# Gates and branch products of the first block with tokens on the output partitions

## What was changed

The gate and branch units hold activations still (128 tokens at a time) and move 512 weight columns, so that a result has tokens on the partitions. Two gate units (the two halves of the depth) now fill one pair of banks, instead of one bank for each unit. The bias of a gate lies along the free axis now; tables of it, 128 x 1024 for each gate, are fetched into the place of the gate by DMA, added to the product by the vector engine, and the scalar engine makes the sigmoid in place. The products of the branches and their sum keep the old form, on tokens-major tiles. The mixed sum is turned back by 16 transposes of 128 x 128 in each layer, in four steps called `merge`, ahead of the output product. The output units are worked in the order 0, 2, 1, 3, and the steps `x_ffn` 0 and 1 move from the middle of `out` 2 to that of `out` 3. The diff is cut; line numbers of the profile are those of the full files.

```diff
-           + [("out", i) for i in range(4)])
+           + [("out", i) for i in (0, 2, 1, 3)])
 NARROW_UP = 4
+BY_TOKEN = ("q", "w", "ga", "gb", "gc")
 
...
-        fills = 2 - 2 * i if kind in ("q", "w") else 2 if kind.startswith("br") else 0 if kind in ("down", "out") else 1
-        parts = 1 if kind == "up" else 1 + i if kind in ("q", "w") else 1 + i % 2 if kind == "out" else 4 if (kind, i) == ("down", FT // 2 - 1) else max(fills, 1)
-        reader = "act" if kind in ("rz", "ga", "gb", "gc") else "dve"
+        fills = 2 - 2 * (i % 2) if kind in BY_TOKEN else 2 if kind.startswith("br") else 0 if kind in ("down", "out") else 1
+        parts = 1 if kind == "up" else 1 + i % 2 if kind in BY_TOKEN or kind == "out" else 4 if (kind, i) == ("down", FT // 2 - 1) else max(fills, 1)
+        reader = "act" if kind == "rz" else "dve"
...
-    put(("ga", 0), ("chunk", 0), ("mask", 0), ("chunk", 1), ("mask", 1))
+    put(("ga", 0), ("gate_rows", 0), ("chunk", 0), ("mask", 0), ("chunk", 1), ("mask", 1))
     put(("ga", 1), ("chunk", 2), ("mask", 2), ("chunk", 3), ("mask", 3), ("blocks_out", 0), ("tok", 0), ("keys", 1), ("clear", 0),
         ("blocks_turn", 0))
-    put(("ga", 2), ("invert", 0), ("tok", 1), ("post", 0), ("post", 1))
+    put(("ga", 2), ("invert", 0), ("tok", 1), ("post", 0), ("post", 1), ("gate_rows", 1))
     put(("ga", 3), ("tok", 2))
     amid(("gb", 0), ("flip", 0))
...
+    amid(("gc", 0), ("gate_rows", 2))
     amid(("gc", 2), ("gn", 1))
     put(("gc", 2), ("gn", 2))
-    amid(("br2", 1), ("mix", 0))
-    put(("br2", 1), ("mix_low", 0))
-    amid(("out", 2), ("x_ffn", 0), ("x_ffn", 1))
+    amid(("br2", 1), ("merge", 0), ("merge", 1))
+    put(("out", 0), ("merge", 2), ("merge", 3))
+    amid(("out", 3), ("x_ffn", 0), ("x_ffn", 1))
...
+def gate_block(core, kind, n, m):
+
+    return by_token(core, GA_ if kind == "ga" else GB_, m)[:, BLOCK * n:BLOCK * n + BLOCK]
+
+
+def merge_bank(i):
+
+    used = [b for b, _, _ in PLAN_A[UA["br2", 1]][4]]
+    return 7 if i % 2 == 0 else [b for b in range(GEMM_BANKS) if b not in used][0]
...
         elif kind in ("ga", "gb", "gc"):
-            made(core, eng, rows, u)
-            g = "abc".index(kind[1])
-            if kind == "gc":
-                eng.wait_ge(*sem("summed").upto(4))
-            for k in range(2):
-                act(flat(core, (GA_ if g == 0 else GB_) + 2 * i + k), bank[banks[0][0]][:, k * T:k * T + T],
-                    ACT.Sigmoid, sem(f"act_emptied{banks[0][0]}") if k else None,
-                    bias=vec[:, VA["b_gate"] + 8 * g + 2 * i + k:][:, 0:1])
-        elif kind == "br2":
-            for k in range(i, 2):
-                mixed_high(2 * i + k)
+            if i % 2 == 0:
+                return
+            for m in range(2):
+                b, _, n = rows[u - 1][4][m]
+                eng.wait_ge(*sem(f"dve_emptied{b}").upto(n))
+                g = gate_block(core, kind, i // 2, m)
+                act(g, g, ACT.Sigmoid, sem("act_values"))
         elif kind == "up":
             ffn(i)
 
-    def mixed_high(n):
-        eng.wait_ge(*sem("summed").upto(4 + n + 1))
-        act(core.xh[:, 8 + 2 * n:][:, 0:2, :], core.a(GA_ + 2 * n, 2), ACT.Copy, sem("mix_high"))
+    def merge(i):
+        eng.wait_ge(*sem("outputs_turned").next(eng))
+        act(core.xh[:, 8 + 2 * i:][:, 0:2, :], heads(bank[merge_bank(i)], T), ACT.Copy, sem("mix_high"))
+
+    def gate_rows(g):
+
+        if g == 0:
+            eng.wait_ge(*sem("weighted").upto(4))
+        elif g == 1:
+            eng.wait_ge(*sem("outputs_turned").upto(2))
+        else:
+            eng.wait_ge(*sem("summed").upto(4))
+        eng.dma_start(by_token(core, GA_ if g == 0 else GB_, 1), core.dram["gate_rows"][int(stage[1]), g]).then_inc(
+            sem("weights_in").sem, 16)
 
...
+        elif kind in ("ga", "gb", "gc"):
+            if i % 2 == 0:
+                return
+            if i == 1:
+                eng.wait_ge(sem("weights_in").sem, 16 * (4 * int(stage[1]) + "abc".index(kind[1]) + 2))
+            for m in range(2):
+                b = rows[u - 1][4][m][0]
+                made(core, eng, rows, u, m)
+                did(tt(gate_block(core, kind, i // 2, m), bank[b][:], gate_block(core, kind, i // 2, 1), ALU.add),
+                    sem(f"dve_emptied{b}"))
         elif kind in ("br0", "br1", "br2"):
             g = int(kind[2])
-            for k in range(2):
-                at = 4 * i + 2 * k
-                src = flat(core, (GA_ if g == 0 else GB_) + at, 2)
-                if i == 0 and k == 0:
-                    emptied(core, eng, rows, UA["g" + "abc"[g], 3])
-                made(core, eng, rows, u, k)
-                did(tt(src, bank[banks[k][0]][:], src, ALU.mult), sem(f"dve_emptied{banks[k][0]}"))
+            for m in range(2):
+                b = banks[m][0]
+                src, total = (gate_block(core, name, i, m) for name in ("g" + "abc"[g], "ga"))
+                eng.wait_ge(*sem("act_values").upto(6 + 4 * g + 2 * i + m + 1))
+                made(core, eng, rows, u, m)
+                did(tt(src, bank[b][:], src, ALU.mult), sem(f"dve_emptied{b}"))
                 if g:
                     line.settled()
-                    did(tt(flat(core, GA_ + at, 2), flat(core, GA_ + at, 2), src, ALU.add), sem("summed"))
-                if g == 2 and i + k == 1:
-                    for at_ in ((0, 2) if i == 0 else (at,)):
-                        low(8 + at_, 2, core.a(GA_ + at_, 2), "mix_high", "mix_ready")
+                    did(tt(total, total, src, ALU.add), sem("summed"))
...
-    def mix_low(_):
-        low(14, 2, core.a(GA_ + 6, 2), "mix_high", "mix_ready")
+    def merge(i):
+        eng.wait_ge(*sem("mix_high").next(eng))
+        high = core.xh[:, 8 + 2 * i:][:, 0:2, :].bitcast(F32)
+        did(tt(core.xl[:, 8 + 2 * i:][:, 0:2, :], heads(bank[merge_bank(i)], T), high, ALU.subtract), sem("mix_ready"))
 
...
+    def branch_half(u, m):
+
+        kind, i, _, _, fills = rows[u]
+        bank, reader, _ = fills[m]
+        if m == 0:
+            eng.wait_ge(sem("slab_high").sem, first + u + 1)
+        banks.fill(bank, reader)
+        wh, wl = (w[(first + u) % PARTS][:].rearrange("p (k n) -> p k n", k=4) for w in (core.wh, core.wl))
+        gemm_tokens(core, eng, core.bank[bank][:], [lambda k=k: inputs[kind](i + m, k) for k in range(4)], m, wh, wl, True, True,
+                    None if m else first + u).then_inc(sem("products").sem, 1)
+
+    def branch_by_depth(u):
+
+        kind, i, _, _, fills = rows[u]
+        eng.wait_ge(sem("slab_split").sem, first + u + 1)
+        for b, reader, _ in fills:
+            banks.fill(b, reader)
+        wh, wl = (w[(first + u) % PARTS][:].rearrange("p (k n) -> p k n", k=4) for w in (core.wh, core.wl))
+        for k in range(4):
+            at = inputs[kind](i, k)
+            for m in range(2):
+                out, part = core.bank[fills[m][0]][:], slice(m * P, m * P + P)
+                eng.matmul(out, core.xh[:, at, part], wh[:, k, :], start=k == 0, stop=False, skip_group_check=True)
+                eng.matmul(out, core.xl[:, at, part], wh[:, k, :], start=False, stop=False, skip_group_check=True)
+                last = eng.matmul(out, core.xh[:, at, part], wl[:, k, :], start=False, stop=k == 3, skip_group_check=True)
+                if k == 3:
+                    last.then_inc(sem("products").sem, 1)
 
...
-        if i == 0:
+        later = i % 2
+        b = (rows[u - 1][4] if later else fills)[m][0]
+        if not later:
             banks.fill(b, "dve")
 
         def x_tile_(k):
-            at = k + 4 * i
+            at = k + 4 * later + 8 * kind.startswith("g")
             if kind == "w" and m == 0 and k % 2 == 0:
                 eng.wait_ge(*sem("x_ready").upto(at // 2 + 1))
             return at
 
         ats = [lambda k=k: x_tile_(k) for k in range(4)]
-        last = gemm_tokens(core, eng, bank[b][:], ats, m, wh, wl, i == 0, i == 1, None if m else first + u)
-        if m or i:
+        last = gemm_tokens(core, eng, bank[b][:], ats, m, wh, wl, not later, later == 1, None if m else first + u)
+        if m or later:
             last.then_inc(sem("products").sem, 1)
+
+    def merge(i):
+        eng.wait_ge(*sem("summed").upto(4 + 2 * (i // 2) + 2))
+        b = merge_bank(i)
+        banks.hold(b, "mix_ready", sem("mix_ready").upto(i + 1)[1])
+        for j in range(2):
+            for m in range(2):
+                ins = eng.transpose(bank[b][:, j * T + m * P:][:, 0:P], by_token(core, GA_, m)[:, T * i + P * j:][:, 0:P],
+                                    core.const("ident"))
+        ins.then_inc(sem("outputs_turned").sem, 1)
 
...
-                s = tiles(w[PAIRED] if kind == "br0" else w, [512 * i + P * j for j in range(4)])
+                s = rows_by_block(w[PAIRED] if kind == "br0" else w, 0, BLOCK * i)
```

(90 more changed lines are left out.)

## The computation

```python
proj = rms_norm(h, norm_mix[l]) @ w_in[l]
# ... three branches y_a (attention), y_b (short convolution), y_c (recurrence), each 256 x 512
branches = jnp.stack([y_a, y_b, y_c], axis=2)
up = jnp.einsum('bsgc,gcd->bsgd', branches, w_branch[l])
gates = jax.nn.sigmoid(gate_pre + b_gate[l]).reshape(bsz, seq, N_BRANCH, D_MODEL)
mixed = jnp.sum(gates * up, axis=2)
h = h + mixed @ w_out[l]
h = h + conv_glu_ffn(rms_norm(h, norm_ffn[l]), ffn_up[l], ffn_conv[l], ffn_down[l])
```

## Baseline

| what | before |
|---|---|
| time, median of 3 runs | 1649.46 us (1648.49 to 1649.52) |
| time of the profiled execution | 1648.83 us |
| its span | 1647.0 us |
| tensor engine busy (matmul) | 1632.9 us, 99% |
| vector engine busy | 1184.5 us, 72% |
| scalar engine busy | 971.8 us, 59% |
| read from memory | 266.51 MB, 163 GB/s over the span |

### Its profile

One profiled execution on the slowest core, in us unless ns is written; L12 is line 12 of the kernel. 1 busy time (PEld: TensorE's weight loads), 2 busy tenths in 40 slices (PEclk: granted clock), 3 DMA queues, 4 the chain that ended last, 5 costly groups with the idle time before them and its releaser, 6 DMA issues.

```text
span 1647.0 us, 27390 instructions
## 1 busy us (share of the span) xinstructions
PE 1632.9 (99%) x11188; PEld 1417.7 (86%) x11188; DVE 1184.5 (72%) x1666; ACT 971.8 (59%) x1485; POOL 187.2 (11%) x193
## 2 busy tenths in 40 slices
PE   9999999999999999999999999999999999999998
PEld 6999999988888999999988878778788887788886
DVE  7877447699888975547898985767756657667655
ACT  7674525556567566345555575665774556657743
POOL 0763400000001945100000000000000000000000
PEclk9999999999999999999999999999999999999999
DMA  7443633455545424525465546335345563444452
GB/s 292 154 154 110 193 104 131 177 182 195 190 172 203 157 100 157 169 86 191 139 224 191 191 160 221 128 132 177 139 166 180 181 210 133 147 163 152 143 190 77
DMA packets 48892, 270.11 MB, mean 164 GB/s; under 512 B 13632, under 2 KB 14656, under 8 KB 17024
## 3 DMA queue, kind: packets, MB, share of 16 engines
q1 hardware_dynamic: 38448, 265.22, 46.3%
q10 hardware_dynamic: 9712, 2.62, 0.7%
q0 software_dynamic: 608, 0.53, 0.2%
HBM read 266.51 MB, written 1.84 MB: 163 GB/s over the span
## 4 chain that ended last, share of the span: by engine, by line
PE 90%; DVE 5%; ACT 2%; issue 1%; DMA 1%; SPq 0%; DVEq 0%; ACTq 0%
PE bank L1768 15%; PE bank L1769 15%; PE bank L1773 15%; PE bank L1705 8%; PE bank L1710 7%; PE bank L1706 7%; PE bank L1660 7%; PE bank L1665 3%; DVE w_low L1037 2%; PE bank L2830 2%; DVE arena L1222 1%; PE bank L2130 1%; PE bank L2818 1%; ACT w_high L609 1%; PE bank L2862 1%
## 5 line engine op out<-in xcount | busy, mean ns | idle before, releaser
L1037 DVE TENSOR_TENSOR w_low<-slab,w_high 128x2048 fp32r<-128x2048 f32 x249 | 573.0, 2309 | 205.4 <-ACT w_high L609 198.3
L609 ACT ACTIVATE w_high<-slab 128x2048 fp32r<-128x2048 f32 x249 | 470.6, 1896 | 109.9 <-PE bank L1773 89.2
L1768 PE MATMUL bank<-w_high,act 128*128 128x512 f32 x1120 | 444.3, 397 | 2.3 <-DVE arena L1231 0.9
L1769 PE MATMUL bank<-w_high,act 128*128 128x512 f32 x1120 | 437.0, 390 | 0.0
L1773 PE MATMUL bank<-w_low,act 128*128 128x512 f32 x1120 | 309.6, 390 | 0.0
L1705 PE MATMUL bank<-act,w_high 128*128 128x256 f32 x1024 | 258.6, 289 | 0.0
L1768 PEld LDWEIGHTS bank<-w_high,act 128*128 128x128 f32 x1120 | 210.4, 188 | 49.9 <-issue 6.9
L1706 PE MATMUL bank<-act,w_high 128*128 128x256 f32 x1024 | 251.7, 283 | 0.0
L1773 PEld LDWEIGHTS bank<-w_low,act 128*128 128x128 f32 x1120 | 210.3, 188 | 44.6
L1769 PEld LDWEIGHTS bank<-w_high,act 128*128 128x128 f32 x1120 | 210.6, 188 | 40.9
L1705 PEld LDWEIGHTS bank<-act,w_high 128*128 128x128 f32 x1024 | 195.8, 191 | 7.9 <-issue 5.6
(11 more groups left out here) (264 smaller groups left out, 1843.1 us busy)
## 6 DMA issues: line engine op xcount, KB each, us to landing
slab<-stream_a SPq DMA_DIRECT2D x143, 1024.0 KB, 4.9
slab<-stream_b SPq DMA_DIRECT2D x104, 1024.0 KB, 4.9
arena<-x_t SPq DMA_DIRECT2D x4, 256.0 KB, 6.6
slab<-stream_a ACTq DMA_DIRECT2D x2, 512.0 KB, 6.1
residual<-x_tok SPq DMA_DIRECT2D x1, 1024.0 KB, 11.5
lora_weights<-lora SPq DMA_DIRECT2D x2, 512.0 KB, 6.0
lora_weights<-final_rows SPq DMA_DIRECT2D x2, 512.0 KB, 5.8
d_inverse<-arena ACTq DMA_DIRECT2D x2, 256.0 KB, 4.2
```

Source lines behind the costliest of these rows:

```text
L609: line.did(eng.activation(core.wh[u % PARTS][:, 0:SLAB_WIDTH[u]], core.slab[u % SLABS][:, 0:SLAB_WIDTH[u]], ACT.Copy), core.sem("slab_high"))
L1037: line.did(line.eng.tensor_tensor(core.wl[u % PARTS][:, 0:SLAB_WIDTH[u]], core.slab[u % SLABS][:, 0:SLAB_WIDTH[u]], core.wh[u % PARTS][:, ...
L1768: eng.matmul(out, core.xh[:, at, columns_], wh[:, k, :], start=first and k == 0, stop=False, skip_group_check=True)
L1769: eng.matmul(out, core.xl[:, at, columns_], wh[:, k, :], start=False, stop=False, skip_group_check=True)
```

## On the chip

Change in run time: +1.0%.

| kernel | median | against before, 95% interval |
|---|---|---|
| before | 1649.46 us (5 runs) | |
| after | 1666.23 us (1666.06 to 1667.91, 5 runs) | 1.0104 (1.0094 to 1.0115) |

The account below looks back on a forecast made before the run. Bound by the tensor engine (90% of the chain matmuls). 11.5 us from wider products less 3.5 us of turns leaves 8.0; less 3 to 4 us of waits, about 4.5 to 5 gained: 1644.5 us, range 1639 to 1651.

Parts of the forecast that it names:

- Products of 512 columns cost 226 ns against 120 ns for 256: Gate units on the tensor engine: 5.44 us a unit instead of 5.76, over 18 units in two layers, 11.5 us gained.
- 32 turns at 110 ns cost 3.5 us: Tensor engine, mixed sum: 16 added turns of 128x128 per layer cost 3.5 us in all, leaving 8.0 us.
- The additions hardly show, and the scalar engine loses as much: Vector engine: 12 bias additions per layer, about 0.68 us each, little seen except in the first two gate units.
- The strongest way to the other side: Gate units and joints: in-order vector engine delivers splits and masks late, 5 us or more a layer; slower had chance 0.15.
- Two joints get tighter, 3 to 4 us: Before the first turn and at the feed-forward residual's rounding and split: waits of 1.5 to 2 us per layer.
- the vector engine has too much work, so a wait that is removed comes back: Rival in the experiments: removed waits return at the next split; 1660 us or more with both units reordered; no chance given.
- The turns and the order of the output units: Rival in the experiments: mixed-sum turns and new output order cost the time; 1664 us or more if reordered; no chance given.

## Afterwards

### Why the prediction was wrong

The forecast was 1644.5 us, 5 us faster; the kernel took 1666.2 us, 16.8 us slower.

**The main cause.** The tensor engine stood idle for 13.3 us, waiting for PSUM banks that the vector engine's new bias additions empty, and those additions stood behind the split of a later slab in the engine's fixed order. A further 5.7 us went to products at half clock, 1.2 of 2.4 GHz, behind three of these four idle stretches. With the additions of two gate units in each layer (`gb` 1 and `gc` 3) moved ahead of that split and the rounding before it, and nothing else changed, the kernel took 1651.1 us: 15.1 of the 16.8 us came back. With `gc` 3 alone it took 1658.2 us, with `gb` 1 alone 1658.3. At `gb` 1 two splits also took 7.55 us instead of 4.6 beside work of GpSimd; by an estimate from these rows the wait there needs both, the order and the slow splits. No run took the slow splits away.

**Step by step.**

- *Products of 512 columns cost 226 ns against 120 ns for 256, which saves 0.32 us a unit, 11.5 us in all.* The spacing was right, the term too large. Where gate units stand in a row, four took 21.98 us instead of 23.20, 0.30 us each (169.30 to 191.28 with both units reordered, 169.62 to 192.82 before). Where small work of the recurrence cuts into them, a half saved 0.11 us (2.95 against 3.06 from its start to the next work). There the second product starts late, 0.34 us behind the first at 512 columns and 0.22 at 256, which the sum had not. After 15 of the 18 units of the first layer (the start of `gc` 3: 258.81 with both units reordered, 262.00 before) the reordered kernel was 3.2 us ahead, 0.1 us of it from ahead of the gates, and it had lost 0.6 us behind a late mask (below) on the way, so the products saved 0.24 us a unit. The whole is then 8 to 9 us and not 11.5. That agrees with what is left in the ledger of the kernel after: 17.3 us of span, less 13.3 of bank waits, 5.7 of half clock, 3.2 of turns, 1.2 behind the masks, 0.9 more than before ahead of the feed-forward units (1.4 against 0.5) and 0.9 behind `br0`, is -7.9 us.
- *32 turns at 110 ns cost 3.5 us.* Right: each group of eight took 0.8 us, 3.2 us in all.
- *The additions hardly show, and the scalar engine loses as much.* This step failed. It priced the additions as work (24 x 0.68 us) on an engine that is busy for 72% of the span, and found room. (Nor did the scalar engine shed as much: its busy time fell by 4.7 us, while that of the vector engine rose by 20.3.) What counts is when each one is done, since it gives a bank back. Before, the scalar engine emptied the bank of each gate unit, and every gate unit had one bank of three; after, a pair of units holds two, the next pair wants one of them back at once, and the release waits for an engine that has put a split ahead of it. The strongest way to the other side that the prediction named, about 1654 us, had the right engine but the wrong victim: it saw late splits and masks, 5 us a layer, and not late banks. What the kernel after shows of that is small: from the start of the products that wait for the last of the masks in `ga` 1 to that of the next ones it was 2.56 us instead of 1.96, 0.6 us a layer.
- *Two joints get tighter, 3 to 4 us.* (8.0 less this is 4 to 5 us; the forecast took the upper end.) At the first turn the kernel after shows no wait, since the long wait ahead of `br2` had let the vector engine catch up; with that one gone it is 1.6 us a layer. Ahead of the feed-forward units 0.7 us a layer was measured (about 0.25 before). Together 1.4 us in the kernel after, below the term, and 4.6 us in the reordered one.
- *The clock wasn't in the sum.* It had been near full (0.999) in the kernel before, whose longest listed wait of that engine was 1.8 us. An idle stretch of 4.2 us cost 5.8 us in the first layer and 6.7 in the second.

Of the rivals, "the vector engine has too much work, so a wait that is removed comes back" is refuted as the main cause by 1651.1 us with the same 24 additions in place; it holds for the 3.2 us that reappear at the turn. "The turns and the order of the output units" is refuted by the same run, which has both. With the first `br2` unit worked one half of the tokens after the other, and the order on the vector engine left alone, the kernel still took 1663.2 us: the wait moved on to the turn.

The Trainium skill, "TensorE: Matmul & The Clock Gate", Part 1, says that the clock gate passes half of the pulses or all of them. The stretches at a granted clock of 0.50 agree, and the one that reads 0.56 (671.4 to 675.3) holds some of each. The same page, under "Wait — 56ns, not 53.3ns?", gives a start-to-start of 215.7 ns at full and 426.7 ns at half clock for 512 columns. The half-clock rows here agree (427 ns), the full-clock rows don't: they show 226, and the measurement decides.

Even with both units reordered the change doesn't win: 1.0012 of before. The faster products, about 8 us, stand against 3.2 us of turns, 1.6 us still waited ahead of `br2`, 3.2 us waited at the turns, 1.2 us behind the masks and 0.9 us more than before ahead of the feed-forward units, 10.1 us together. Whether a further reordering brings it below the kernel before wasn't tried.

### What to carry to other kernels

When the work that drains a PSUM bank moves to another engine, don't price it by its duration; read from the timeline where it would stand in that engine's order, and which product needs the bank next. With three banks in rotation and two held at a time, a drain that stood behind one 2.3 us split, which itself waited 1.1 us, stalled the tensor engine for 4.2 us. Put drains ahead of work that is needed only a unit later. And count an idle stretch of a busy tensor engine at more than its length: here the clock fell behind three of four, at a cost of 1.6 to 2.5 us each.

### What the runs showed of the hardware

- Idle stretches of nearly the same length had different ends. In `gb` 2 of the first layer PE waited 2.33 us and the granted clock stayed at 1.00 (185.30 to 188.20); in the second layer it waited 2.43 us and the clock was 0.56 from 671.4 to 675.3. The length alone does not decide it: with only the additions of `gc` 3 moved, PE waited 2.28 us at both places, and it was the first layer that lost the clock (0.52) and the second that kept it:

```profile
184.75:188.20 3.45, 3.45 (x8) 2.72 (x9) 0.95 (x2) 3.00 (x3) 1.63 (x3) 0.52 0.93 295
667.59:671.10 3.51, 3.51 (x15) 2.92 (x16) 1.00 (x2) 3.02 (x3) 1.62 (x3) 1.00 0.93 300
```

  After the waits of 0.8 and 1.6 us with both units reordered it stayed at 1.00.
- Between products of different width only the columns' time differs. At full clock 512 columns are 213.3 ns and 256 are 106.7 ns (2.4 GHz); the starts are 226 to 227 and 120 ns apart. Both have 13 ns more, each with a new stationary tile. Twice as many products of half the width cost that twice; in a steady row this is all that the wide form saves.
- A split (2.29 us) took 3.6 to 3.8 us while GpSimd (POOL) ran long operations, and one of GpSimd's also took longer in such a stretch. The POOL timeline after, at the two splits that take 7.55 us:

```profile
176.18 2.41 POOL L2436 TENSOR_TENSOR arena<-arena,constants_a 128x1024 f32<-128x1024 f32 x1 [0.18 <-POOL arena L2430]
178.55 3.95 POOL L2402 TENSOR_TENSOR arena<-arena,vectors 128x1024 f32<-128x1024 f32 x1
```

and that of the kernel before, where the same operation ran mostly outside the splits:

```profile
180.76 1.90 POOL L2332 TENSOR_TENSOR arena<-arena,vectors 128x1024 f32<-128x1024 f32 x1
```

By the Trainium skill, "GPSIMD Engine Reference", "1. Specifications", GpSimd's way into the on-chip memory is shared with the vector engine and contended by vector instructions with two inputs there, as a split has. These rows agree with it. They also look like turns and not like two engines at half speed: with the additions of `gb` 1 alone moved, a split started at 176.57, GpSimd's operation ended at 178.05, the split at 180.19, and GpSimd's next at 181.95, as if each had waited for the one before and then run at nearly its own length (2.3 and 1.9 us). In the kernel before, a GpSimd addition of 64 columns took 2.27 us beside a split and 0.33 us behind it. No run here took one of the two away, so the cause is argued and not shown.
